# Raw input rows turned as they land, the row factor applied at the projection's evictions, and the last two experts' rows summed over three pairs of banks

### Which function is being tuned?

```python
h = rmsnorm(x, norm1_g)                       # x * rsqrt(mean(x*x) + eps) * g
z = h @ w_in                                  # 1024 -> 4420 columns
u, q, k, v, qi, ik, wi, g_pool, g_attn = split_cols(z)
x = x + (sigmoid(g_pool) * (pool_mix(u) @ Bp) + sigmoid(g_attn) * (sparse_attention(q, k, v, qi, ik, wi) @ Ba)) @ w_out
h2 = rmsnorm(x, norm2_g)
# router: top 4 of 32 experts per token, softmax over the four
# expert e: gu = h2 @ w_gate_up[e] + b;  a = g * sigmoid(1.702 g) * (u + 1), clamped;  a @ w_down[e] + b
x = x + sum over a token's experts of gate * expert(h2)
```

### Which lines change?

At the head: SP issues the x tiles, constants and gain itself, in the order x tile 0, constants, gain, tiles 1 and 2, and the weights right behind them without a wait. PE turns the raw x tile by tile, as each lands, in half tiles of four transposes; DVE alone evicts the six halves with the gain. The row factor is made beside this, with its root's table fetched early by a dummy root, and is now a factor of every eviction of z. `z_block(0)` begins with the first unit and takes the second unit's half afterwards. The small bias product stands behind `z_block(0)`, and POOL's small loads wait until both first units have landed.

At the tail: the last turn is taken apart. The gate transposes of expert 31 stand between the two halves of expert 30's `down`, its activation goes to a tile of its own (`aT2`), its selection to `back2`. The rows of expert 30 are combined for all three token tiles into three pairs of banks (6 and 7, 0 and 1, 2 and 3) without an add, expert 31's `down` follows, and its rows are summed onto the same banks; DVE adds each tile's sum to x once. Each token tile is written out by itself.

```diff
-        xn = at("xn", 28, [P, NT, D])
...
+        back2 = at("back2", 99.5, [P, NT, P])
+        aT2 = at("aT2", 108, [P, KC, SLOTS])
...
+        def sums(t):
+
+            return (6, 0, 2)[t]
...
-            sp.wait_ge(x_in[NT - 1], 16)
+            for t in range(NT):
+                src = I["x_prompt"][0, t * P:(t + 1) * P, :] if t < 2 else I["x_sample"].rearrange("b s d -> (b s) d")
+                sp.dma_start(x[:, t, :], src).then_inc(x_in[t], 16)
+                if t == 0:
+                    sp.dma_start(cst[:], I["c_keep"]).then_inc(cst_in, 16)
+                    sp.dma_start(g1[:], I["norm1_g"][0].rearrange("(p c) -> p c", c=KC)).then_inc(cst_in, 16)
...
-            sp.wait_ge(passes_done, 1)
-            sp.dma_start(O[0][0].rearrange("(t p) d -> p t d", p=P), x[:, 0:2, :]).then_inc(out_sem, 16)
-            sp.wait_ge(passes_done, 2)
-            sp.dma_start(O[1].rearrange("b s d -> (b s) d"), x[:, 2, :]).then_inc(out_sem, 16)
-            sp.wait_ge(out_sem, 16 * 2)
+            for t in range(NT):
+                sp.wait_ge(passes_done, 2 * (t + 1))
+                dst = O[0][0, t * P:(t + 1) * P, :] if t < 2 else O[1].rearrange("b s d -> (b s) d")
+                sp.dma_start(dst, x[:, t, :]).then_inc(out_sem, 16)
+            sp.wait_ge(out_sem, 16 * NT)
...
+            pool.wait_ge(unit_in[0], 16)
+            pool.wait_ge(unit_in[1], 16)
...
         def _(act):
-            for t in range(NT):
-                src = I["x_prompt"][0, t * P:(t + 1) * P, :] if t < 2 else I["x_sample"].rearrange("b s d -> (b s) d")
-                act.dma_start(x[:, t, :], src).then_inc(x_in[t], 16)
-            act.dma_start(cst[:], I["c_keep"]).then_inc(cst_in, 16)
-            act.dma_start(g1[:], I["norm1_g"][0].rearrange("(p c) -> p c", c=KC)).then_inc(cst_in, 16)
-
             act.wait_ge(eps_set, 1)
+            A.activation(rsx[:, 0:1], eps, ACT.Sqrt).then_inc(root_set, 1)
             for t in range(NT):
                 act.wait_ge(x_in[t], 16)
                 if t:
                     act.wait_ge(sumsq_done, t)
                 A.activation(square[:], x[:, t, :], ACT.Square, accum_out=ssx[:, t:t + 1]).then_inc(sumsq_done, 1)
             act.wait_ge(sumsq_done, NT)
+            act.wait_ge(root_set, 1)
             A.activation(rsx, ssx, ACT.Sqrt, bias=eps, scale=1.0 / D).then_inc(rms_done, 1)
-
-            act.wait_ge(cst_in, 32)
-            for c in range(0, KC, 2):
-                act.wait_ge(ht_turned, c + 1)
-                A.activation(hT[:, c, :], bank[c][:, 0:TOK], ACT.Copy, scale=g1[:, c:c + 1]).then_inc(ht_ready_a, 1)
-
-
-            act.wait_ge(pe_small, 1)
-            A.activation(bvec[:], bank[6][0:H, 0:NREL], ACT.Copy).then_inc(small_out, 1)
+            act.wait_ge(rsx_ready, 1)
...
+                    r = rsx[:, t:t + 1]
                     if n == 0:
-                        last = A.activation(zu[:, t, :], src[:, 0:w], ACT.Copy)
+                        last = A.activation(zu[:, t, :], src[:, 0:w], ACT.Copy, scale=r)
...
             z_block(0)
 
+            act.wait_ge(pe_small, 1)
+            A.activation(bvec[:], bank[6][0:H, 0:NREL], ACT.Copy).then_inc(small_out, 1)
...
-                for a in range(2):
+                for a in range(1 if final else 2):
...
+                    if not final:
+                        rows_out(units + UNITS)
...
+            units = turns * (2 * UNITS) + KC
+            sigmoid(turns * 2 + 2)
+            rows_out(units + UNITS)
+            act.wait_ge(back_turned, turns * 2 + 2)
+            A.activation(back2[:], bank[5][:, 0:TOK].rearrange("p (t q) -> p t q", t=NT), ACT.Copy).then_inc(back_ready, 1)
+            rows_out(units + (UNITS + 4))
...
+            dve.wait_ge(cst_in, 32)
+            for m in range(2 * NT):
+                t, hf = divmod(m, 2)
+                dve.wait_ge(ht_turned, m + 1)
+                V.tensor_tensor(hT[:, 4 * hf:4 * hf + 4, t * P:(t + 1) * P], bank[m][:, :].rearrange("p (c q) -> p c q", c=4),
+                                bc(g1, 4 * hf, [(1, 4), (0, P)]), ALU.mult).then_inc(ht_ready, 1)
             dve.wait_ge(rms_done, 1)
-            step(V.reciprocal(rsx, rsx))
-            for t in range(NT):
-                V.tensor_scalar(xn[:, t, :], x[:, t, :], rsx[:, t:t + 1], None, ALU.mult).then_inc(xn_ready, 1)
-            dve.wait_ge(cst_in, 32)
-            for c in range(1, KC, 2):
-                dve.wait_ge(ht_turned, c + 1)
-                V.tensor_scalar(hT[:, c, :], bank[c][:, 0:TOK], g1[:, c:c + 1], None, ALU.mult).then_inc(ht_ready_v, 1)
-
+            V.reciprocal(rsx, rsx).then_inc(rsx_ready, 1)
+            dve.wait_ge(rsx_ready, 1)
...
-                V.tensor_copy(late_z(t), bank[7][:, :]).then_inc(z_out, 1)
+                V.tensor_scalar(late_z(t), bank[7][:, :], rsx[:, t:t + 1], None, ALU.mult).then_inc(z_out, 1)
...
             turn(turns, True)
+            n = turns * 2 + 1
+            dve.wait_ge(back_turned, n)
+            place_of(n, 3 * n + 1)
+            weigh(n, PAIRS_E - 1, 1)
+            activate(n, PAIRS_E - 1, 1, aT2, 3 * n + 2, 3 * n + 3)
             for t in range(NT):
-                add_rows(turns * 2 + 2, t)
-                if t >= 1:
-                    dve.wait_ge(y_added, turns * 12 + (12 + 2 * t + 2))
-                    dve.sem_inc(passes_done, 1)
+                dve.wait_ge(y_part, 3 * n + (t + 4))
+                for h in range(2):
+                    V.tensor_tensor(x[:, t, 512 * h:512 * h + 512], x[:, t, 512 * h:512 * h + 512],
+                                    bank[sums(t) + h][:, :], ALU.add).then_inc(passes_done, 1)
...
-            pe.wait_ge(xn_ready, NT)
-            for c in range(KC):
-                for t in range(NT):
-                    last = T.transpose(bank[c][:, t * P:(t + 1) * P], xn[:, t, c::KC], ident)
+            for m in range(2 * NT):
+                t, hf = divmod(m, 2)
+                pe.wait_ge(x_in[t], 16)
+                for q in range(4):
+                    last = T.transpose(bank[m][:, q * P:(q + 1) * P], x[:, t, 4 * hf + q::KC], ident)
                 last.then_inc(ht_turned, 1)
-
-            pe.wait_ge(relb_in, 32)
-            pe.wait_ge(ht_ready_a, 4)
-            pe.wait_ge(ht_ready_v, 4)
-            T.matmul(bank[6][0:H, 0:NREL], relb[:], onehot[:], start=True, stop=True).then_inc(pe_small, 1)
...
+            pe.wait_ge(ht_ready, 2 * NT)
+            for half in range(2):
+                unit_wait(pe, half)
+                for t in range(NT):
+                    for c in range(4 * half, 4 * half + 4):
+                        last = z_part(0, t, c)
+                    if half:
+                        last.then_inc(z_done, 1)
+            pe.wait_ge(z_done, NT)
+            pe.sem_inc(released, 2)
+
+            pe.wait_ge(relb_in, 32)
+            T.matmul(bank[6][0:H, 0:NREL], relb[:], onehot[:], start=True, stop=True).then_inc(pe_small, 1)
...
+            def turn_places(n):
+
+                pe.wait_ge(pickg_ready, n + 1)
+                for t in range(NT):
+                    last = T.transpose(bank[5][:, t * P:(t + 1) * P],
+                                       pickg[:, t, :, :].rearrange("p a s -> p (a s)"), ident)
+                last.then_inc(back_turned, 1)
...
                     for w in range(4):
-                        down(place + (KC if more else 0) + w, i, w)
+                        if final and w == 2:
+                            pe.wait_ge(z_added, 2 * n + 2)
+                            turn_gates(n + 1)
+                        down(place + KC + w, i, w)
...
-            pe.wait_ge(y_out, turns * 2 + 3)
-            pe.wait_ge(back_ready, turns * 2 + 3)
+            n = turns * 2 + 1
+
+            def combine_last(t, rows, start):
+
+                for h in range(2):
+                    last = T.matmul(bank[sums(t) + h][:, :], rows[64 * h:64 * h + 64, t, :], yS[64 * h:64 * h + 64, :],
+                                    start=start, stop=not start)
+                last.then_inc(y_part, 1)
+
+            pe.wait_ge(back_ready, n + 1)
+            turn_places(n)
+            pe.wait_ge(y_out, n + 1)
+            pe.wait_ge(y_added, 6 * n)
+            pe.wait_ge(z_added, 2 * n + 2)
             for t in range(NT):
-                if t == 0:
-                    pe.wait_ge(y_added, turns * 12 + 12)
-                combine(turns * 2 + 2, t)
+                combine_last(t, back, True)
+            pe.wait_ge(at_ready, n + 1)
+            for w in range(4):
+                down(KC + UNITS + w, turns, w, aT2)
+            pe.wait_ge(y_out, n + 2)
+            pe.wait_ge(back_ready, n + 2)
+            for t in range(NT):
+                combine_last(t, back2, False)
 
 
 # ---- launch: one core; inputs and outputs as the reference has them ----
```

105 lines of the change are left out of this document (52 added, 53 removed).

### Where does the old version spend its time?

How to read it: one execution, slowest core, us unless ns; L and a number is a source line. 1 busy time by engine, 2 the same in 40 slices (tenths; PEclk the granted TensorE clock), 3 DMA queues, 4 the chain that set the end, 5 groups by cost and what they waited for, 6 DMA issues and landing times.

```text
span 1379.0 us, 15153 instructions
## 1 busy us (share of the span) xinstructions
PE 1310.8 (95%) x6011; PEld 578.0 (42%) x6011; DVE 430.8 (31%) x779; ACT 189.9 (14%) x361; POOL 34.4 (2%) x37
## 2 busy tenths in 40 slices
PE   5999997789899999999999999999999999999996
PEld 2435444765455434344343443434434344343422
DVE  1047004132143343322433223332233323333223
ACT  3121112230111110101101111011110101101000
POOL 4000004000000000000000000000000000000000
PEclk9999999889998999999999999999999999999998
DMA  9131231031626999999999999999999999999993
GB/s 320 62 122 62 95 120 63 1 130 62 261 102 239 367 428 429 428 428 429 428 428 430 427 429 430 426 430 429 427 430 429 427 429 429 428 430 428 428 430 135
DMA packets 45716, 443.14 MB, mean 321 GB/s; under 512 B 4931, under 2 KB 6747, under 8 KB 20606
## 3 DMA queue, kind: packets, MB, share of 16 engines
q1 hardware_dynamic: 41344, 434.93, 75.6%
q10 hardware_dynamic: 3054, 4.90, 1.0%
q0 software_dynamic: 1296, 2.99, 0.7%
HBM read 439.27 MB, written 3.53 MB: 321 GB/s over the span
## 4 chain that ended last, share of the span: by engine, by line
PE 77%; DMA 3%; DVE 2%; ACT 1%; issue 0%; SPq 0%; DVEq 0%; POOL 0%; PEldq 0%
PE bank L1494 33%; PE bank L1505 16%; PE bank L1514 7%; PE bank L1480 7%; PE bank L1351 3%; PE bank L1432 3%; PE bank L1556 2%; DMA ring<-in_w_down 2%; PE bank L1569 1%; DMA wpool<-in_w_pool 1%; PE bank L1363 1%; PE bank L1362 1%; PE bank L1333 1%; PE bank L1332 1%; DMA ring<-in_w_out 1%; ACT logit L614 1%
## 5 line engine op out<-in xcount | busy, mean ns | idle before, releaser
L1494 PE MATMUL bank<-ring,xT 128*64 128x512 f32 x2048 | 475.2, 600 | 1.0 <-DVE xT L1057 0.7
L1494 PEld LDWEIGHTS bank<-ring,xT 128*64 128x64 f32 x2048 | 132.8, 136 | 285.0 <-issue 278.4
L1505 PE MATMUL bank<-ring,aT 128*64 128x512 f32 x1024 | 227.7, 597 | 2.4 <-DMA ring<-in_w_down 2.4
L1081 DVE TENSOR_TENSOR x<-x,bank 128x512 f32<-128x512 f32 x198 | 127.2, 684 | 129.1 <-PE bank L1514 129.1
L1161 PE MATMUL bank<-ring,hT 128*128 128x512 f32 (+1 forms) x384 | 161.9, 582 | 2.2 <-DMA ring<-in_w_in 1.9
L1505 PEld LDWEIGHTS bank<-ring,aT 128*64 128x64 f32 x1024 | 72.4, 138 | 143.1 <-issue 138.6
L1514 PE MATMUL bank<-yS,back 64*128 64x512 f32 x396 | 112.8, 646 | 8.4 <-DVE x L1081 7.6
L1094 DVE TENSOR_TENSOR gz<-bank,bguT 128x512 f32<-128x512 f32 x64 | 41.2, 686 | 221.8 <-PE bank L1556 221.8
L1161 PEld LDWEIGHTS bank<-ring,hT 128*128 128x128 f32 x384 | 73.5, 193 | 86.8 <-issue 82.8
L1480 PEld LDWEIGHTS bank<-pick,h 128*128 128x128 f32 x768 | 88.8, 195 | 13.2 <-issue 13.2
L1480 PE MATMUL bank<-pick,h 128*128 128x128 f32 x768 | 91.8, 281 | 1.0 <-DVE pick L1013 1.0
(11 more groups left out here) (253 smaller groups left out, 783.4 us busy)
## 6 DMA issues: line engine op xcount, KB each, us to landing
ring<-in_w_gate_up SPq DMA_DIRECT2D x128, 2048.0 KB, 17.3
ring<-in_w_down SPq DMA_DIRECT2D x64, 2048.0 KB, 17.3
ring<-in_w_in SPq DMA_DIRECT2D x16, 1024.0 KB, 8.1
ring<-in_w_out SPq DMA_DIRECT2D x4, 1024.0 KB, 5.9
ring<-in_cache_k SPq DMA_DIRECT2D x2, 1024.0 KB, 6.7
ring<-in_cache_v SPq DMA_DIRECT2D x2, 1024.0 KB, 6.7
ring<-in_w_branch_pool SPq DMA_DIRECT2D x2, 1024.0 KB, 6.8
ring<-in_w_branch_attn SPq DMA_DIRECT2D x2, 1024.0 KB, 11.2
```

What stands on the lines that cost most here:

```text
L1081: V.tensor_tensor(x[:, t, 512 * h:512 * h + 512], x[:, t, 512 * h:512 * h + 512], bank[6 + h][:, :], ALU.add).then_inc(y_added, 1)
L1494: last = T.matmul(bank[j][64 * r:64 * r + 64, :], xT[:, w, SLOTS * a:SLOTS * a + SLOTS], src[:, FF * r + 512 * j:FF * r + 512 * j + 512], ...
L1505: last = T.matmul(bank[4][64 * r:64 * r + 64, :], aT[:, c, :], src[:, o:o + 512], start=(c == 0), stop=(c == KC - 1))
```

### How long did it take before?

| | |
|---|---|
| timed runs | 1380.25, 1384.34 and 1384.99 us, median 1384.34 |
| the profiled execution | 1380.85 us, its span 1379.0 us |
| TensorE busy | 1310.8 us, 95% of the span |
| VectorE busy | 430.8 us, 31% |
| ScalarE busy | 189.9 us, 14% |
| DMA | 443.14 MB moved, mean 321 GB/s |

### Faster or slower?

The kernel now needs 1.7% less time.

The changed kernel takes 1358.53 us (median of four runs, 1357.54 to 1359.91); the kernel before, beside it, 1383.32 (1380.25 to 1384.99). The ratio is 0.9833, 95% interval 0.9819 to 0.9847. The profiled execution took 1357.54 us with a span of 1355.7, against 1380.85 and 1379.0: 23.3 us less span.

What follows compares the result with a forecast made beforehand. The expert stage was taken as bound by its weight stream with TensorE just behind, so only the ends were costed: head 11.9 plus tail 10.9 is 22.8 us, off 1382.6 about 1360 us, range 1355 to 1369.

Steps and rivals of the forecast that it cites:

- half clock in the first block: Sign of being wrong, in z_block(0): passes at half clock instead of 0.43 us pitch from the start.
- The head: Kernel start up to the end of z_block(0): 11.9 us won, bounds 6.6 to 13.2.
- The start: Head: z_block(0) starts at 11.4 instead of 21.54, 10.1 us won; bounds of the start 10.6 and 13.5.
- The clock: z_block(0): the 2.9 us lost at half clock are won back, bounds 0 and 2.9.
- Rival A: Head: clock not won back, as transposes leave it low or it falls in the gap; 19.9 us, 1363; chance 0.22.
- What the head gives back: Behind z_block(0): 0.64 us for the small bias product, 0.45 us for evictions carrying a factor.
- GpSimd's wait: Head: GpSimd's small loads, held until both first units land, come before they are wanted and cost nothing.
- rival D: Behind z_block(0): bias product waits for GpSimd's late table loads; slower by 0.5% if they land from 62 us; chance 0.02.
- Rival B: Head: loads, not the row factor, set the start; head gives 6 to 9 us, 1363 to 1366; chance 0.13.
- Between the head and the stream: Attention and branches up to the first expert load: microseconds won at the front move the whole stream; no own term.
- The tail: Last down of expert 30 to the end of the span: 10.9 us won, bounds 9 to 11.5.
- The combines: Tail: three combines of expert 30 in a row with no add between, 1.15 us each, 3.45 us.

Runs made afterwards that it cites:

- e1: The changed kernel's head with the old tail; 1369.62 us, ratio 0.9912 to the kernel before.
- e2: The changed kernel's tail with the old head; 1370.89 us, ratio 0.9922 to the kernel before.
- e4: The changed kernel with 16 transposes of a made-up identity on TensorE ahead of the first x transposes; 1360.69 us.
- e6: The changed kernel with its new load order, but x multiplied by the row factor ahead of the transposes as before; 1366.49 us.
- e11: The changed kernel with expert 31's gate transposes behind the whole of expert 30's down instead of between its halves, head unaltered; 1359.20 us.
- e12: The changed kernel with idle identity transposes in TensorE's waits, 96, 28 and 24 in the attention stage and 5 in the head; 1352.97 us, ratio 0.9793.
- e5: The changed kernel without GpSimd's waits for the two first weight units before its small loads; 1369.87 us.
- e7: The changed kernel with each token tile combined into banks 6 and 7 and added before the next, as before; 1370.55 us.
- e8: The changed kernel with the 4 KB gain issued from ScalarE's queue instead of SyncE's; 1358.80 us.

### Why was the prediction right, point by point?

**The sum** was 22.8 us and the span lost 23.3; by medians it is 24.8, and 1358.5 was measured where 1360 was forecast. Its two stretches were the right ones, e1 and e2 show them to add. But inside the sum, errors of both signs met: the head gave 2.1 less than forecast, and 1.5 between head and stream, 0.5 in the stream and 0.6 in the tail came on top. That the total is within 0.5 us is luck. One of the prediction's own signs of being wrong, half clock in the first block, did appear.

**The head** was to give 11.9 us, or 12.4 without the 0.45 for evictions behind `z_block(1)`, and gave 9.8 up to there. The start: 12.14 instead of 11.4, because x tile 1 landed at 7.6 and not at about 6. The traffic as a whole was near the forecast, 1.78 MB by 7.5 us for 1.77 by 7.3, though 389 GB/s had been read at 21.5 to 27.3 us and from megabyte units. The step that failed is the assumption that the transfers land one after the other: at 7.62 us 1.83 MB had passed and tile 1 was only just complete. The first unit, too, landed at 11.6 and not at 10.0 to 10.6, 0.5 us ahead of the block.

The clock: 2.9 us were counted as won back, 1.2 were. Rival A named the right cause, with wrong reasons for it: transposes don't leave the clock low (e4, e6, e11 show that they raise it), and it doesn't fall in the gap ahead of the block, which e11 has too (0.96 us). What the slow profiles share is a wait of 0.77 to 0.99 us for x tile 1 within the row of transposes, and e12, which fills it, has full clock. In executions without that wait (e11) the block began at 11.00 and ended at 31.84, where the forecast had 11.4 and 32.2: both terms were right, to a few tenths of a microsecond, for a run in which the tile is in time.

What the head gives back was right: the bias product shifts what follows by 0.73 us (0.64 forecast). The scaled evictions grew by the 0.09 us taken (0.53 instead of 0.44 for the index part, 0.69 instead of 0.60 for a bank) and cost 0.36 us where 0.45 was forecast: the transposes of the softmax's result begin 195.56 us after `z_block(1)`, and 195.20, 195.23 and 195.21 in the kernel before, e2 and e6, which have no factor there.

**GpSimd's wait** was costed at nothing. TensorE did not wait for those loads: the bias product ran at 34.82, right behind `z_block(0)`, and rival D did not come. But I left out what the wait is worth. The estimate that the first unit lands by 10.0 rests on GpSimd keeping out of the way, and e5 shows 8.0 us of the head's 9.8 hanging on it. Rival B, the loads setting the start, is what the kernel would have had without these two lines, and at a higher price: `z_block(1)` would have won 1.8 us and not 6 to 9.

**Between the head and the stream** I had assumed that microseconds won in front move everything by as much. They moved it by 1.5 us more: 0.4 lost up to the first pool pass, 1.9 won from there to the transposes of `mixed` (62.2 instead of 64.1 us), where the kernel before has more passes at half clock; the granted clock over 200 to 300 us was 0.91 instead of 0.88. This term was absent; in the profiles above it moves by up to 5 us, nearly a quarter of the change, and nothing in the change aims at it.

**The tail** was to give 10.9 and gave 11.5, plus 0.5 in front of it. The order of events came as written: transposes within the wait, three combines in a row, six adds without a gap, 19.5 us to the end for 20. The combines were mis-sized: 0.95 us each for 1.15. The clock isn't the reason, for it was full where the earlier trace rows has the 1.15. A window of the kernel before:

```profile
1368.00:1370.00 2.00, 1.13 (x4) 0.31 (x4) 0.54 (x1) 0.15 (x1) 0.00 (x0) 1.00 0.00 0
```

Four passes by themselves take 1.13 us at this clock, twelve in a row 2.85: each lasts 0.59 us or more, but in a row the next starts before it ends. `down` 31 took 7.04 us in the chain for 6.89.

### What carries over to other kernels?

When a kernel is bound by a stream, cost its two ends apart, and cost the order of the loads at the start as a part of its own: here two waits that keep small transfers out of the way were worth more than the arithmetic that was moved. A wait on TensorE can cost its own length and then slow passes behind it (2.6 us in e7), so a step that removes alternation can be worth more than the sum of its waits. Before comparing kernels by a few microseconds, look at the granted clock of stretches that the edit doesn't touch; where they differ, fill TensorE's waits to their full length with idle transposes, sized by a row of the same form at full clock.

### What did the runs show of the hardware?

- The recorded clock reads 1.00 over 12 to 15.3 us of the changed kernel, while passes there start some 0.85 us apart and take 0.92 to 1.22 us; in e8 and e11 the same passes start 0.43 us apart under the same reading. Here, at the start of a program, the duration of a pass tells the clock and the record doesn't.
- A 128x128 transpose in fp32 lasts 421 ns and comes every 0.21 to 0.23 us at half clock, and lasts 272 ns and comes every 0.11 us at full clock. It is the same for one identity tile (5 in 1.27 us in the head of e12, 96 in 10.64 in its attention stage) and for different tiles (16 in 3.67 us in the changed kernel, in 1.97 in e12).
- The same head, unaltered, began its first block at 11.00 in one execution and at 12.0 to 12.5 in four others; there a wait of 0.8 to 1.0 us for one tile goes with some 3 us at the next block, of which 1.7 to 2.4 are passes at half clock in the first.
